# Ten expert slots, double block buffers, written-out expert loops and an earlier load of the norm vectors in a hybrid decoder layer

## The diff under test

- Ten slots in a ring. Chunk n goes into slot n % 10, whichever expert it belongs to (`load(n)`), and waits for the readers of chunk n - 10. Chunk 9 waits for none: it goes out when the rows of `x1` are stored.
- The norm vectors are issued when the tables are made, in front of chunk 10, and no longer behind the last chunk.
- `xt`, `gu`, `ys`, `sgm`, `hT` and the scatter's index have two buffers each, `xg` has four. Each wait for a buffer looks two experts back in place of three (four in place of six for `xg`). The PSUM banks stay as they are, three deep.
- The loops over the experts are written out for all 32, on each engine.

```diff
-BODY = 6
-E_LOOP, E_TAIL = 4, 28
-RING = 9
+NXG = 4
+RING = 10
...
+        def landed(n):
+
+            return s_wx[n % RING], sum(32 if m % 3 < 2 else 16 for m in range(n % RING, n + 1, RING))
+
+        def read_by(n):
+
+            return (s_guh, s_gup, s_yp)[n % 3], n // 3 + 1
...
+            def load(n):
+
+                if n >= RING:
+                    sp.wait_ge(*read_by(n - RING))
+                chunk(n % 3, n // 3, slot[n % RING], s_wx[n % RING])
...
             sp.wait_ge(s_zt, TT)
             sp.wait_ge(s_lg, 1)
-            chunk(2, 2, 2)
-
-            def next_chunks(i, c):
-
-                e = i * BODY + c
-                sp.wait_ge(s_guh, e - 2)
-                chunk(0, e, c % 3)
-                sp.wait_ge(s_gup, e - 2)
-                chunk(1, e, c % 3)
-                sp.wait_ge(s_yp, e - 2)
-                chunk(2, e, c % 3)
...
+            load(8)
+            sp.wait_ge(s_x1o, 16 * TT)
+            load(9)
+
+            sp.wait_ge(s_tab, 1)
             for dst, src in ((lnG, A["ln1_g"]), (lnB, A["ln1_b"]), (ln2G, A["ln2_g"]), (ln2B, A["ln2_b"])):
                 sp.dma_start(dst[:, :], src.rearrange("(a n) -> a n", a=1).to_broadcast([P, D])).then_inc(s_l2, 16)
+            for n in range(RING, 3 * NE):
+                load(n)
+
             sp.wait_ge(s_gup, NE - 2)
...
-            with pe.Fori(0, (E_TAIL - E_LOOP) // BODY) as i:
-                for c in range(E_LOOP, E_LOOP + BODY):
-                    expert(i, c)
-            for e in range(E_TAIL, NE):
-                expert(0, e)
-            down(0, NE - 1)
+            block_t(0)
+            for e in range(NE):
+                expert(e)
+            down(NE - 1)
```

More of the change, by code:

```diff
@@ L484, in _ @@
                 if hc == 24:
-                    chunk(2, 1, 1)
+                    load(5)
                     sp.wait_ge(s_rec, 8)
@@ L545, in _ @@
                     for c in range(3):
-                        chunk(c, ex, 0, slot[c], s_ov["w"])
+                        chunk(c, ex, slot[c], s_ov["w"])
                 sp.wait_ge(s_ov["free"], NOV + 1)
-            for j in range(3):
-                sp.wait_ge(s_sct[j], 16 * len(range(j, NE, 3)))
+            for e in (NE - 2, NE - 1):
+                sp.wait_ge(*stored(e))
             for n in ORDER:
@@ L673, in _ @@
             pool.wait_ge(s_x1o, 16 * TT)
-            for j in range(BODY):
+            for j in range(NXG):
                 link(gp.memset(xg[j][:, :], 0.0))
@@ L707, in scatter @@
                 store(ys[j], idD[j], s_sct[j])
[L709 to L712, removed]
-                if e:
[L714 to L720, removed]
+            for e in range(NXG):
+                gather(e)
+            for e in range(NE):
+                if e + NXG < NE:
+                    gather(e + NXG)
+                if e:
+                    scatter(e - 1)
+            scatter(NE - 1)
             pool.wait_ge(s_tabo, 1)
@@ L724, in _ @@
             with pool.If(n_over > 0):
-                for j in range(3):
-                    pool.wait_ge(s_sct[j], 16 * len(range(j, NE, 3)))
+                for e in (NE - 2, NE - 1):
+                    pool.wait_ge(*stored(e))
                 pool.sem_inc(s_ov["free"], 1)
@@ L1080, in product_down, with expert @@
                 last.then_inc(signal, 1)
[L1082 to L1088, removed]
-            pe.wait_ge(s_tabc, 3)
-            block_t(0, 0)
-            for e in range(E_LOOP):
-                expert(0, e)
-            with pe.Fori(0, (E_TAIL - E_LOOP) // BODY) as i:
-                for c in range(E_LOOP, E_LOOP + BODY):
-                    expert(i, c)
-            for e in range(E_TAIL, NE):
-                expert(0, e)
-            down(0, NE - 1)
+            def expert(e):
+                gate_up(e)
+                if e + 1 < NE:
+                    block_t(e + 1)
+                if e:
+                    down(e - 1)
+                gate_up_t(e)
+            pe.wait_ge(s_tabc, 3)
+            block_t(0)
+            for e in range(NE):
+                expert(e)
+            down(NE - 1)
             pe.wait_ge(s_tabo, 1)
@@ L1347, in _, with scale_out @@
[L1347 to L1354, removed]
+                if e >= 2:
+                    act.wait_ge(s_gt, e - 1)
+                sc.activation(gu[e % 2][:, :], bank[1 + e % 3], ACT.Copy).then_inc(s_gue, 1)
+            def scale_out(e):
+                act.wait_ge(s_yp, e + 1)
+                if e >= 2:
+                    act.wait_ge(*stored(e - 2))
+                sc.activation(ys[e % 2][:, :], bank[5 + e % 3], ACT.Copy, scale=tabW[:, e:e + 1]).then_inc(s_ye, 1)
@@ L1356, in _ @@
+            scale_out(NE - 1)
             act.wait_ge(s_tabo, 1)
@@ L1893, in hidden @@
                 dve.wait_ge(s_h1, e + 1)
-                if c >= 3:
-                    dve.wait_ge(s_yp, e - 2)
-                v.tensor_tensor(hT[j][:, :, :], sgm[j][:, :, :], t4[:, :, CAP:P], ALU.mult).then_inc(s_hh, 1)
-            def expert(i, c):
-                if not (isinstance(i, int) and c + 1 == NE):
-                    copy_xt(i, c + 1)
-                hidden(i, c)
-            t4 = bank[4].rearrange("p (q s) -> p q s", q=4)
-            copy_xt(0, 0)
-            for e in range(E_LOOP):
-                expert(0, e)
@@ L1907, in _, with expert @@
-            with dve.Fori(0, (E_TAIL - E_LOOP) // BODY) as i:
-                for c in range(E_LOOP, E_LOOP + BODY):
-                    expert(i, c)
-            for e in range(E_TAIL, NE):
-                expert(0, e)
+                if e >= 2:
+                    dve.wait_ge(s_yp, e - 1)
+                v.tensor_tensor(hT[e % 2][:, :, :], sgm[e % 2][:, :, :], t4[:, :, CAP:P], ALU.mult).then_inc(s_hh, 1)
+            def expert(e):
+                if e + 1 < NE:
+                    copy_xt(e + 1)
+                hidden(e)
@@ L1913, in _ @@
+            t4 = bank[4].rearrange("p (q s) -> p q s", q=4)
+            copy_xt(0)
+            for e in range(NE):
+                expert(e)
             dve.wait_ge(s_xr, 16 * TT)
```

155 lines of the change are left out of this document (68 added, 87 removed).

## The program it belongs to

```python
x1 = layer_norm(ALPHA * x + merged @ w_o, ln1_g, ln1_b)
# per expert e of 32, on the rows routed to it:
h = jax.nn.silu(xi @ w_gate[e]) * (xi @ w_up[e])      # 1024 -> 512
return h @ w_down[e]                                   # 512 -> 1024
y = layer_norm(ALPHA * x1 + ff, ln2_g, ln2_b)
```

## Where the time went without the edit

| | us |
|---|---|
| median of 3 runs | 1086.09 (1086.08 to 1087.08) |
| the profiled execution, its own time | 1086.75 |
| its span in the profile | 1085.0 |
| TensorE busy | 913.7 (84%) |
| VectorE busy | 424.3 (39%) |
| ScalarE busy | 268.5 (25%) |
| GpSimd busy | 128.5 (12%) |

### Profiler output for the unedited kernel

The page is one execution under the profiler, slowest core; times in us unless marked ns, Lnnn a source line. Parts: engine busy times, 40 slices in busy tenths (PEclk is TensorE's granted clock), DMA queues, the critical chain, the costliest instruction groups (busy, mean ns, idle before and its releaser), DMA issues.

```text
span 1085.0 us, 14679 instructions
## 1 busy us (share of the span) xinstructions
PE 913.7 (84%) x5765; PEld 623.9 (58%) x5765; DVE 424.3 (39%) x879; ACT 268.5 (25%) x503; POOL 128.5 (12%) x205
## 2 busy tenths in 40 slices
PE   5999999899999999989079987887778788888742
PEld 4999999888998999989033332232223222223210
DVE  4754867765546453621831211111111111111176
ACT  3546444444443422111401110100110011001111
POOL 2000300000000010200221111111111110110003
PEclk8999999889999999999579999999999999999976
DMA  9214722112222524293537999999999999999952
GB/s 294 83 45 82 195 84 80 39 47 71 79 79 61 141 80 117 79 367 124 246 131 312 417 422 424 419 421 423 424 420 422 423 423 422 421 424 423 399 189 79
DMA packets 87161, 266.69 MB, mean 246 GB/s; under 512 B 29351, under 2 KB 60211, under 8 KB 66594
## 3 DMA queue, kind: packets, MB, share of 16 engines
q1 hardware_dynamic: 80066, 250.64, 59.6%
q0 software_dynamic: 7040, 15.28, 3.9%
HBM read 261.06 MB, written 15.16 MB: 255 GB/s over the span
## 4 chain that ended last, share of the span: by engine, by line
PE 50%; DMA 29%; DVE 10%; SPq 6%; ACT 2%; issue 2%; POOL 1%; DVEq 0%; POOLq 0%; ACTq 0%
PE ps L766 29%; DMA slot<-in_w_up 24%; PE ps L1051 8%; PE ps L1078 4%; SPq L477 4%; DMA xr<-x_half 2%; DMA raw<-in_w_o 2%; PE ps L808 1%; PE ps L890 1%; PE ps L856 1%; PE ps L880 1%; PE ps L1034 1%; DMA vec<-in_ln_b 1%; DVE hL L1492 1%; POOL zT L642 1%
## 5 line engine op out<-in xcount | busy, mean ns | idle before, releaser
L1051 PE MATMUL ps<-slot,xt 128*64 128x512 f32 x512 | 242.2, 620 | 79.3 <-DMA slot<-in_w_up 77.0
L1052 PE MATMUL ps<-slot,xt 128*64 128x512 f32 x512 | 242.5, 621 | 0.0
L1051 PEld LDWEIGHTS ps<-slot,xt 128*64 128x64 f32 x512 | 67.9, 142 | 225.8 <-issue 147.7
L766 PE MATMUL ps<-xTh,wh 128*128 128x260 f32 x704 | 148.5, 293 | 0.0
L766 PE MATMUL ps<-xTh,rawL 128*128 128x260 f32 x704 | 143.7, 286 | 0.0
L766 PE MATMUL ps<-xTl,wh 128*128 128x260 f32 x704 | 143.6, 286 | 0.0
L1884 DVE TENSOR_TENSOR xt<-ps,g 128x512 f32<-128x512 f32 x32 | 22.1, 692 | 297.1 <-PE ps L1034 297.1
L1411 DVE TENSOR_TENSOR rawL<-raw,wh 128x1024 fp32r<-128x1024 f32 x68 | 84.1, 1241 | 86.9 <-ACT wh L1147 86.5
L1078 PE MATMUL ps<-slot,hT 128*64 128x512 f32 x512 | 116.9, 598 | 1.4 <-DVE hT L1896 1.4
L766 PEld LDWEIGHTS ps<-xTh,wh 128*128 128x128 f32 x704 | 111.5, 193 | 3.3 <-issue 2.2
L766 PEld LDWEIGHTS ps<-xTl,wh 128*128 128x128 f32 x704 | 111.0, 193 | 0.0
(11 more groups left out here) (328 smaller groups left out, 1225.6 us busy)
## 6 DMA issues: line engine op xcount, KB each, us to landing
slot<-in_w_down SPq DMA_DIRECT2D x32, 2048.0 KB, 28.8
slot<-in_w_gate SPq DMA_DIRECT2D x64, 1024.0 KB, 28.9
slot<-in_w_up SPq DMA_DIRECT2D x64, 1024.0 KB, 32.0
raw<-in_w_in SPq DMA_DIRECT2D x18, 1024.0 KB, 5.1
raw<-in_w_in SPq DMA_DIRECT2D x16, 256.0 KB, 4.5
raw<-in_w_lru_out SPq DMA_DIRECT2D x4, 1024.0 KB, 5.1
raw<-in_w_attn_out SPq DMA_DIRECT2D x16, 256.0 KB, 4.6
raw<-in_w_o SPq DMA_DIRECT2D x4, 1024.0 KB, 5.7
```

The source lines that it names most:

```text
L766: last = mm(out_of[:, a, 0:HT], w[:, k, :], x[:, k, a * HT:(a + 1) * HT], start=(k == 0 and n == 0), stop=(k == KT - 1 and n == 2))
L1051: mm(out[0:CAP, :], tokens, w[:, q, :], start=start, stop=stop)
L1052: last = mm(out[CAP:P, :], tokens, w[:, 4 + q, :], start=start, stop=stop)
```

## A guess before measuring

The prediction took the kernel as bound by weight transfers on full DMA engines from 578.39 us on. Terms -4.97 - 4.97 + 2.0 + 0.7 = -7.2 us gave a median of 1078.9 us, range 1075.5 to 1083.5.

## Timing with the edit

The edit saved 0.65% of the run time.

The changed kernel takes 1080.16 us (median of four runs, 1078.25 to 1080.76), the kernel before 1086.59 in the same session (1086.08 to 1088.53). The ratio is 0.9935, with a 95% interval of 0.9916 to 0.9953: 5 to 9 us faster, about 6.4 by the medians. Forecast were 7.2 us and 1078.9. The profiled execution took 1080.51, its span 1078.7, which is 6.3 less than the span before.

What follows compares the result with a forecast made beforehand.

Steps and rivals of the forecast that it cites:

- The chain that sets the end: Expert stage to end: start of the full DMA stretch (578.39 us), plus the bytes behind it, plus fixed work.
- Tenth slot, -4.97: Chunk 9 goes out before 547 us into idle DMA time, so the full stretch carries one chunk less: -4.97 us.
- Norm vectors, -4.97: Four loads moved from between `w_down` and `xr2` to the tables, so `xr2` lands earlier at the end: -4.97 us.
- The `f` branch: Rival at the end: late pieces or sums of `f` take up to 2.5 us of the vectors' gain, 1081.4 us; chance 0.07.
- The first gather, +2.0 (0 to 5.4): Start of the expert stage: the norm vectors' queue delays the first gather and so the full stretch, +2.0 us.
- Buffers, 0: Expert loop: two buffers in place of three, four gathers in place of six, add no wait that counts, 0 us.
- Written-out loops, +0.7 (0 to 10.6): Expert loop: ten instruction packets in the full stretch, spread over 16 engines, +0.7 us; all on the last engine, 10.6.
- The sum: Whole kernel: terms add to -7.2 us against the profiled 1086.75, giving 1079.5, or 1078.9 for the median.
- The fetches on the last engine: Rival in the expert loop: all ten fetches use the last-ending DMA engine, 1088.8 us; chance 0.05 whole, 0.12 partly absorbed.
- the gather held as in the full stretch: Rival at the first gather: delay of +5.4 us in place of +2.0, total 1082.3 us; chance 0.07.
- nothing gained by the moves: Rival: chunk and vectors only fill time the queue would lose elsewhere, no change, 1086.1 us; chance 0.04.

Runs made afterwards that it cites:

- e3: Changed kernel with nine slots and the norm vectors behind the last chunk again, leaving double buffers and written-out loops: 1086.44 us, ratio 0.9993 to the kernel before.
- e1: Changed kernel with the norm vectors issued behind the last chunk again, ten slots kept: 1081.28 us, ratio 0.9944 to the kernel before.
- e2: Changed kernel with nine slots in the ring, norm vectors still issued behind the tables: 1084.14 us, ratio 0.9971 to the kernel before.
- e4: Changed kernel with the norm vectors issued when the first gathered rows are transposed, not when the tables are made: 1075.91 us, ratio 0.9898 to the kernel before.
- e6: Changed kernel with four more transfers of norm-vector size behind the vectors, into a spare DRAM tensor: 1080.02 us, ratio 0.9931 to the kernel before.
- e5: Kernel before with its loops over the experts written out on all five engines, nothing else changed: 1086.17 us, ratio 0.9987 to the kernel before.
- e8: e4 with the down product of expert 0 ahead of the gate and up products of expert 1: 1074.64 us, ratio 0.9878 to the kernel before.

## Looking back

### Why the prediction was right, point by point

**The chain that sets the end.** Right. The table cuts nine executions into the same parts, and the three parts that the change was to move follow their own edits alone: the stretch is 438.1 to 438.2 us with ten slots and 443.0 to 443.2 with nine, whatever else is changed; `xr2` is used 10.1 to 10.3 us behind it with the vectors moved and 15.7 to 16.0 without; and the first transpose comes 6.3 to 7.2 us behind the gather's issue where the vectors stand ahead of it, 2.9 to 3.6 where they don't.

**Tenth slot, -4.97.** Measured -5.1 between the two traces and -5.0 in the table. By the ratios it is 5.3 us between e3 and e1, and 3.9 between e2 and the changed kernel.

**Norm vectors, -4.97.** Right in mechanism, somewhat small: the distance from the last gate and up weights to `xr2` fell by 5.7 us (16.0 to 10.3). One reason is in the profile: the vectors move more slowly than weights. In the kernel after the last of the four, issued at 550.50, landed 6.8 us later, 8.1 us after the first one's issue at 549.17, though gathers were among them.

```profile
L528 SPq DMA_DIRECT2D ln2B<-in_ln_b x1: 432/432/432, 550.5 to 550.5; - x1
...
DMA to landing us min/median/max: 6.8/6.8/6.8
```

That is 7.1 us with the prediction's start of 1 us taken off, where 4.97 was reckoned. Part of it is the spacing of the four issues and the gathers' rows. While the engines are full, from 552 to 556 (share 1.00), they move 388 GB/s where weights move 422; at 388 the four vectors would be an estimate of 5.4 us. That the same slowness makes the 0.7 us at the end was not tried by itself. The `f` branch didn't take over: VectorE still waited 1.17 us for `xr2` and never for `f`.

**The first gather, +2.0 (0 to 5.4).** Right in sign and place, too small: this is the term that was mis-sized. It is 3.3 us in the changed kernel and 3.4 in e2, and e4 gives back 4.0 by the ratios. The step that failed is the end of the queue: I put it at 553.6, that is 6.0 us behind the tables, and it was 8.1 us. The place near the end of that queue was right: the last vector landed at 557.3 and the transpose began at 557.34. The reason given for it, that a gather in the full stretch doesn't pass what is queued, was a misreading of the trace of before. Its issues from 690 to 985 us (times from issue to landing, medians):

```profile
slot<-in_w_gate SPq DMA_DIRECT2D x38, 1024.0 KB, 29.3
...
xg<-x_half,idG POOLq DMA_INDIRECT x17, 8.4
```

Weights land 29.3 us after their issue and gathers after 8.4, with never more than 9.2 between 600 and 1000. So a gather does pass most of what is queued ahead of it. Behind the short queue of the four vectors it came with the last of them all the same: it landed within 0.2 us of the fourth vector in the kernel after, in e2 and in e6. In e6 the fourth vector itself took 7.5 us from issue to landing in place of 6.8. The rule of the Trainium skill, "DMA: Bandwidth & Descriptors", section "Queues, rings and completion order", that an engine goes round its queues packet by packet, agrees with that in kind; its estimate of 1.2 to 2.5 us in the prediction lies below the 3.3 and 4.2 that the traces show.

**Buffers, 0.** Right: e3, with both buffers and loops changed, is within 0.2% of before.

**Written-out loops, +0.7 (0 to 10.6).** Right in that it is small; measured 0. The packets came, eight where ten were forecast, as the DMA queues of the kernel after show from 690 to 985:

```profile
q1 hardware_dynamic: 13620, 119.17, 96.5%
q0 software_dynamic: 2960, 5.05, 4.6%
q8 instruction: 8, 0.13, 0.2%
q14 instruction: 4, 0.03, 0.0%
```

The Trainium skill, "Runtime: NRT & Kernel Launch", section "Instruction fetch mechanics", gave an estimate of 8 to 9 by its block of 256 instructions, and the trace agrees with eight.

Their 8 x 1.06 us, by the packet of the earlier trace rows, leave no mark on the length of the stretch. Why the engine that ends last is spared was not shown; it is only excluded that all of them fall on it.

**The sum.** With the measured sizes the chain gives -5.1 - 5.7 + 3.6 - 0.6 = -7.8 us, more than the 6.3 between the two profiled spans. The 1.5 us between are the time at which the first gather was issued (551.05 against 549.54). It isn't the change's: the first store of `x1` rows already began at 525.99 in the kernel after and at 524.22 before, and the first thing that the change does differently, chunk 9, goes out at 534.49. The other runs have the first gather anywhere from 548.4 to 550.9. The last column is 47.4 in two traces and 46.7 to 47.0 in the others; these two, before and e3, are the only ones in which VectorE waits for TensorE's sums of `f` (0.48 us; 0.57 in e3). What brings that wait about isn't the change, since e5 is free of it too, and stays open.

That the sum came so near is in part luck. Against the forecast the vectors gave 0.8 us more, the fetches cost 0.7 less, the last part took 0.6 less and the slot gave 0.1 more, and the way from the gather to the full stretch cost 1.6 more, so the terms' errors cancel to 0.6 us. That the medians differ by 6.4 and not by 7.8 comes with the late start of the stages ahead.

**The rivals.** The fetches on the last engine fell with e3 and e5; the gather held as in the full stretch was closer than I gave it (3.3 to 4.2 of 5.4); the `f` branch fell with VectorE's view; nothing gained by the moves fell with e1 for the slot and with e2 for the vectors.

### What to carry to other kernels

When a stage is bound by transfers from end to end, look for the last idle time of the DMA engines ahead of it, and put bytes there: each 2 MB chunk that goes out early is worth its transfer time, 5 us here, as long as the engines don't run dry behind it (in e8 a chunk sent early was worth only 2 us, since the chunk three behind it went out some 2 us later). So are small loads that stand in front of something waited for at the end. Place such a load behind the small transfer that starts the stage and that all engines wait for, and not ahead of it: ahead of it, it cost 3.3 us of the 5.7 that it was worth at the end, and one wait moved from the tables to the first transpose saved them. Then ask which product frees the first buffers, since its place in the order sets when the full stretch begins.

### What the runs showed that I had not expected

- The first gather, issued behind four vector loads, is late by 3.3 us, and by only 4.2 us when four more are issued beside it. In the full stretch gathers land after 8.4 us while weights issued by SP take 29 us and more.
- The four vector loads, 2 MB written from 4 KB sources, took 8.1 us from the first issue to the last landing where 2 MB of weights take 5.0 us of the full stretch.
- Eight more instruction packets of about 1.06 us each in a full stretch of DMA didn't lengthen it: with them it was 443.0 us, without 443.2.
